# Hybrid decoder layer on 8 cores: gate-column loads issued by ScalarE, and a new order of work on ScalarE and VectorE in the head

## The edit

The two loads of the gate columns are issued by ScalarE after its first square, where SyncE had issued them after the fifth tile of x. VectorE copies the second norm row (the memory's) out of PSUM after the first tile's scaling, where it had done so in the third pass of the loop, and it takes the first key slot's low quarters ahead of `low` in passes 4 and 5. ScalarE runs `high(4)` ahead of the square of tile 6, copies the gates' second half ahead of the high part of slot 3, runs the first head's Silu of the keys ahead of the copy of unit 4, and copies the forget rows ahead of unit 5 and the values' first tap. VectorE splits slot 8 ahead of `m_tables`.

```diff
--- before.py
+++ after.py
@@ -494,11 +494,6 @@
                 place = s % RING
                 if s >= RING:
                     sp.wait_ge(S["unit_done"], last_unit(s - RING))
-                if kind == GATE:
-                    for first, col in ((G_A, R_GA * GH), (M_I, R_MI * GH)):
-                        sp.dma_start(gate_w[:, :, col:col + 2 * GH], w_cols[:, :, first:first + 2 * GH])\
-                            .then_inc(w_loaded[place], 16)
-                    return
                 if kind in (GK, MK):
                     for i, first in enumerate((G_K, G_V) if kind == GK else (M_K, M_V)):
                         sp.dma_start(w_raw[:, place, :, i * P:(i + 1) * P],
@@ -539,7 +534,6 @@
                 sp.dma_start(at[:, :], g.rearrange("(a d) -> a d", a=1)).then_inc(S[row], 16)
             for i in range(5):
                 x_tile(i)
-            load(0)
             x_tile(5)
             load(1)
             x_tile(6)
@@ -799,11 +793,16 @@
                     st[0] += 1
 
             square(0)
+            for first, col in ((G_A, R_GA * GH), (M_I, R_MI * GH)):
+                act.dma_start(gate_w[:, :, col:col + 2 * GH], w_cols[:, :, first:first + 2 * GH]).then_inc(w_loaded[0], 16)
             square(1)
             for i in range(NC):
+                if i == 4:
+                    high(i)
                 if i + 2 < NC + 1:
                     square(i + 2)
-                high(i)
+                if i != 4:
+                    high(i)
                 if i == 2:
                     split_hi(0)
                 if i == 3:
@@ -816,8 +815,8 @@
             act.wait_ge(S["tiny"], 64)
             act.activation(a_exp[:, :], a_exp[:, :], ACT.Exp).then_inc(S["gate_ea"], 1)
             high(NC)
+            advance(3)
             split_hi(3)
-            advance(3)
 
             def first_tap(h, b):
 
@@ -867,13 +866,13 @@
             act.activation(tab[:, 0:GH, T_E:T_L + 1, :].rearrange("p h k c -> p k h c"),
                            ps[:, 3, 0:3 * 48].rearrange("p (k h c) -> p k h c", k=3, h=GH), ACT.Exp)\
                 .then_inc(S["gate_exp"], 1)
+            conv_gate(0, 0)
             advance(5)
-            conv_gate(0, 0)
             keys(0)
+            act.wait_ge(S["gate_rows"], 1)
+            turned_rows(f_rows[:, :])
             advance(6)
             first_tap(0, 1)
-            act.wait_ge(S["gate_rows"], 1)
-            turned_rows(f_rows[:, :])
             advance(7)
             act.wait_ge(S["gate_rows"], 2)
             turned_rows(m_rows[:, 1:SEQ + 1])
@@ -1097,8 +1096,12 @@
             dve.tensor_copy(g_rows[:, 1, :], ps[:, 2:4, :].rearrange("p a b -> p (a b)")).then_inc(S["g_kept"], 1)
             dve.wait_ge(S["g_kept"], 1)
             scale(0)
+            dve.wait_ge(S["g_sent"], 2)
+            dve.tensor_copy(g_rows[:, 0, :], ps[:, 0:2, :].rearrange("p a b -> p (a b)")).then_inc(S["g_kept"], 1)
             for i in range(NC):
                 scale(i + 1)
+                if 4 <= i < 6:
+                    lo_quarters(QUARTERS + (2, 4)[i - 4])
                 low(i)
                 if i == 6:
                     dve.wait_ge(S["tiny"], 64)
@@ -1107,11 +1110,6 @@
                         .then_inc(S["gate_bias"], 1)
                 if i == 2:
                     split_lo(0)
-                if i == 2:
-                    dve.wait_ge(S["g_sent"], 2)
-                    dve.tensor_copy(g_rows[:, 0, :], ps[:, 0:2, :].rearrange("p a b -> p (a b)")).then_inc(S["g_kept"], 1)
-                if 4 <= i < 6:
-                    lo_quarters(QUARTERS + (2, 4)[i - 4])
             dve.wait_ge(S["params_turned"], 1)
             dve.tensor_copy(params[:, 0:PARAMS], ps[:, 3, 0:PARAMS]).then_inc(S["params_out"], 1)
             scale(NC + 1)
@@ -1393,8 +1391,8 @@
                     new_values(0)
                     inverted(0)
                     split_lo(7)
+                    split_lo(8)
                     m_tables()
-                    split_lo(8)
                     split_lo(9)
                     x_most()
                     masked_back(0)
```

## The computation

```python
hn = rms_norm(h_res, norm_g)                       # x is 1024 tokens x 1024
proj = hn @ w_in                                   # q, k, v, gates a and b, z; then the mLSTM and memory columns
qkv = silu(causal_depthwise_conv(concat([g_q, g_k, g_v]), conv_w))      # 4 taps, 6 heads of 128
ck = l2_normalize(ck)                              # keys of a head
g_log = -exp(a_log) * softplus(g_a + dt_bias); beta = sigmoid(g_b)      # the gate columns, 4 groups of 6
o_gdn = gated_delta_rule(cq, ck, cv, g_log, beta)  # chunked, with a triangular inverse
h_ml = mlstm_chunkwise(mq, mk, mv, m_i + i_bias, log_sigmoid(m_f + f_bias))
kv = rms_norm(mem, mem_norm_g) @ w_mem_kv          # 256 memory tokens, 4 heads
out = rms_norm(x + concat([o_gdn, h_ml, o_mem]) @ w_out, final_norm_g)
```

## The kernel as it stood

| | before |
|---|---|
| median of 3 runs | 586.11 us (585.71 to 588.97) |
| span of the profiled execution, slowest core (its own device time isn't among the numbers left) | 583.1 us |
| spans of the 8 cores | 576.4 to 583.1 us |
| busy share of TensorE / VectorE / ScalarE / GpSimd | 94% / 67% / 53% / 8% |
| chain that ended last: TensorE / VectorE / DMA / ScalarE | 71% / 15% / 5% / 5% |
| granted TensorE clock, mean of the slowest core | 0.990 |

### Its profile

The page is one execution under the profiler, slowest core; times in us unless marked ns, Lnnn a source line. Parts: engine busy times, 40 slices in busy tenths (PEclk is TensorE's granted clock), DMA queues, the critical chain, the costliest instruction groups (busy, mean ns, idle before and its releaser), DMA issues.

```text
span 583.1 us, 11983 instructions; the slowest of 8 cores (576.4 to 583.1 us)
## 1 busy us (share of the span) xinstructions
PE 546.7 (94%) x4883; PEld 493.7 (85%) x4883; DVE 390.5 (67%) x987; ACT 310.0 (53%) x646; POOL 45.6 (8%) x76
## 2 busy tenths in 40 slices
PE   6799989999999999999999999999999999998974
PEld 3567789888999888998899988899888998997864
DVE  3876498727536798447974678655789647766784
ACT  4767564327546166561755716368164763456332
POOL 4411100000001001010010100011000110000001
PEclk9998999999999999999999999999999999998998
DMA  7852054730701525200250053400434302414620
GB/s 187 233 168 74 0 154 145 201 98 2 217 1 30 146 60 147 74 1 13 79 146 2 3 153 81 141 6 2 145 87 125 100 1 72 136 31 146 216 73 36
DMA packets 75576, 54.40 MB, mean 93 GB/s; under 512 B 16561, under 2 KB 73728, under 8 KB 75522
## 3 DMA queue, kind: packets, MB, share of 16 engines
q1 hardware_dynamic: 75378, 53.38, 32.4%
q10 hardware_dynamic: 144, 0.26, 0.1%
HBM read 52.32 MB, written 1.31 MB: 92 GB/s over the span
## 4 chain that ended last, share of the span: by engine, by line
PE 71%; DVE 15%; DMA 5%; ACT 5%; issue 3%; SPq 0%; POOL 0%; POOLq 0%; DVEq 0%; ACTq 0%
PE ps L1602 27%; PE ps L1596 24%; DVE w_lo L1058 6%; PE ps L2022 3%; ACT w_hi L743 2%; PE ps L1753 2%; PE ps L1617 2%; DMA w_raw<-in_w_in 2%; DMA x_in<-in_x 2%; PE ps L2035 1%; PE ps L2001 1%; PE ps L2008 1%; DVE block_step L1358 1%; DVE ex L1242 1%; PE ps L1901 1%
## 5 line engine op out<-in xcount | busy, mean ns | idle before, releaser
L1602 PE MATMUL ps<-w_hi,xn_hi 128*128 128x256 f32 x512 | 152.0, 297 | 0.1
L1602 PE MATMUL ps<-w_lo,xn_hi 128*128 128x256 f32 x512 | 147.9, 289 | 0.0
L1602 PE MATMUL ps<-w_hi,xn_lo 128*128 128x256 f32 x512 | 147.7, 288 | 0.0
L1058 DVE TENSOR_TENSOR w_lo<-w_raw,w_hi 128x512 fp32r<-128x512 f32 x172 | 111.5, 683 | 10.3 <-ACT w_hi L743 9.8
L1602 PEld LDWEIGHTS ps<-w_hi,xn_hi 128*128 128x128 f32 x512 | 97.4, 190 | 1.4 <-DVE w_lo L1058 0.8
L1602 PEld LDWEIGHTS ps<-w_lo,xn_hi 128*128 128x128 f32 x512 | 97.5, 190 | 0.3
L1602 PEld LDWEIGHTS ps<-w_hi,xn_lo 128*128 128x128 f32 x512 | 97.3, 190 | 0.6
L1596 PE MATMUL ps<-xn_hi,w_hi 128*128 128x512 f32 (+1 forms) x240 | 90.4, 377 | 1.4 <-DVE w_lo L1058 1.4
L1596 PE MATMUL ps<-xn_lo,w_hi 128*128 128x512 f32 (+1 forms) x240 | 89.7, 374 | 0.0
L1596 PE MATMUL ps<-xn_hi,w_lo 128*128 128x512 f32 (+1 forms) x240 | 89.7, 374 | 0.0
L743 ACT ACTIVATE w_hi<-w_raw 128x2048 fp32r<-128x2048 f32 (+1 forms) x44 | 82.3, 1876 | 7.2 <-DMA w_raw<-in_w_out 5.3
(11 more groups left out here) (330 smaller groups left out, 1041.5 us busy)
## 6 DMA issues: line engine op xcount, KB each, us to landing
w_raw<-in_w_in SPq DMA_DIRECT2D x19, 1024.0 KB, 6.3
w_raw<-in_w_in SPq DMA_DIRECT2D x24, 512.0 KB, 5.4
x_in<-in_x SPq DMA_DIRECT2D x8, 512.0 KB, 9.3
w_raw<-in_w_mem_kv SPq DMA_DIRECT2D x4, 1024.0 KB, 7.8
w_raw<-in_w_out SPq DMA_DIRECT2D x8, 512.0 KB, 4.5
w_raw<-in_w_out SPq DMA_DIRECT2D x4, 640.0 KB, 4.8
x_in<-in_mem SPq DMA_DIRECT2D x2, 512.0 KB, 5.4
w_raw<-in_w_out SPq DMA_DIRECT2D x4, 256.0 KB, 4.9
```

Of the source, the lines that this page charges most:

```text
L1058: ins = dve.tensor_tensor(low, w_raw[at], w_hi[at].bitcast(F32), ALU.subtract)
L1602: return pe.matmul(dst, (xh, xh, xl)[term][:, k, :], (wh, wl, wh)[term][:, k, :], start=(j == 0), stop=(j == UNIT - 1))
```

## Measured

Faster: a run takes 1.2% less time than it did.

The changed kernel took 581.35 us, the median of 9 runs, against 586.23 us for the kernel before in as many. The ratio is 0.9883, with a 95% interval of 0.9853 to 0.9912: 6.9 us less of 586.2 us (5.2 to 8.6 us). One of the nine runs after took 631.33 us because one die ran at a lower granted clock (about 0.85 to 0.89), and the ratio leaves it out. The change makes the kernel faster, by more than was forecast.

What follows compares the result with a forecast made beforehand. TensorE was taken to bound the kernel nearly everywhere behind the head. Closed gaps 4.8 plus row copy 1.2 minus gate loads 0.7 gave 5.3 us, taken as 4.5 us: 581.6 us, range 579.4 to 585.4 us.

Steps and rivals of the forecast that it cites:

- That a microsecond won ahead of a TensorE-bound stretch is kept: Behind the head TensorE hardly waits for anyone, so an earlier start or closed gap should reach the end almost whole.
- other waits that would open: Moved work shifts other waits and VectorE's chain for head 0's inverse may hand part back: 5.3 us taken as 4.5 us.
- The sum of the four waits, 4.8 us: TensorE's gaps in the first 110 us: forget rows 1.6, keys' Silu 1.3, slot's low part 1.1 of 1.4, gate copy 0.5 us.
- SyncE's hold of 6.67 us makes the key slot late: In the head, gate loads hold SyncE; ScalarE's 1.57 us idle for the key slot should mostly vanish, overlapping the copy's gain.
- VectorE's 1.22 us row copy leaves the chain of tiles: In the head, the copy moves to where VectorE idles; counted as 1.2 us won.
- 0.7 us for the gate loads' packets among the tiles: In the head, ScalarE pays for the issues and small packets compete with tiles 1 to 4: 0.7 us taken off.
- The feared other side: In the head, issues hold ScalarE 6.67 us, tiles come 4 to 6 us late, about 589 us; slower by over 0.5%: 0.06.

## Looking back

### Why the prediction was right in direction and too low

The forecast was 581.6 us, 4.5 us less than before, with a range of 579.4 to 585.4 us. The ratio measured with the change is 0.9883 (0.9853 to 0.9912), 6.9 us less, which is 579.3 us and just under that range; the plain median of the runs was 581.35 us. So the direction was right, and the size was too small.

**The main cause.** TensorE is busy 94% of the kernel's span. Behind the head's waits for tiles, up to 110 us, it had four short waits: 0.5 us for the gates' copy, 1.3 us for the Silu of the keys, 1.6 us for the forget rows, and 1.1 us for a weight slot's low part (of 1.4 us in two). The reordering of ScalarE's and VectorE's programs closed all four. With the four moves that aim at these waits alone (the gates' copy ahead of slot 3's high part, the Silu ahead of unit 4's copy, the forget rows ahead of unit 5's, slot 8's split ahead of the tables) the kernel ran at a ratio of 0.9895 (0.983 to 0.996), 6.1 us less. The whole change with the gate loads left on SyncE ran at 0.9882 (0.9843 to 0.9921), like the change itself. The four closed waits, and the clock that came with one of them, are the main cause of the gain.

**That a microsecond won ahead of a TensorE-bound stretch is kept.** This held. In the profile, the median of the eight cores came to the memory scores (at 105 us) 5.95 us earlier than before, and to the level 6 products of head 0, 40 us on, still 5.95 us earlier. The forecast took 0.8 us off for other waits that would open. Some did: from 80 to 110 us four cores (1, 2, 5 and 6) now wait 0.5 to 0.8 us, and core 3 waits 2.9 us, for a weight slot's low part or a copy of ScalarE, because the faster stream reaches weight slots that have only just landed.

**The sum of the four waits, 4.8 us: the term that failed by size.** It priced the gates' wait at its 0.5 us of idle time and the clock behind it at nothing. Behind that wait, five of eight cores fell to half clock (1.2 GHz) for 3.4 us and lost 1.7 us more. With the gates' copy moved alone, the fall was gone on all eight cores, and each ran 17.8 us from the gates' transposes to the keys', where before three had taken this and five had taken 19.4 to 19.5 us. With only this copy put back into the changed kernel, it was back on five cores, and the median core came 1.9 us later to the level 6 products than with the whole change. So this wait was worth 0.5 us on three cores and 2.2 us on five. The granted clock of the stretch behind the gap has no term in the forecast's sum. For a core that had the fall, 1.7 us on top of 4.5 us makes 6.2 us, inside the measured interval of 5.2 to 8.6 us. The other waits gave no more than their idle time. Without the fall, the stretch from the gates' transposes to the keys' went from 17.8 to 16.4 us on every core, which is the Silu's 1.3 us. From the turning of the forget rows to the memory scores, which holds the waits of 1.6 and 1.1 us, the median core won 1.9 us (from 42.4 to 40.5 us) and not 2.7 us; the three cores without new waits (0, 4 and 7) took 39.5 to 39.6 us and won the whole 2.7 us.

**How much of the time is clock.** A core's span times its mean granted clock is a rough estimate of its span at full clock (rough, as TensorE also waits while its clock is down); the rest is the clock's share. On the mean of the eight cores the kernel before has 575.1 us and 6.0 us (24 runs), and beside it the change with the gate loads left on SyncE has 571.1 us and 4.1 us (8 runs). By this estimate 4.0 us came from closed waits, near the 4.5 us of the forecast, and 1.9 us from the clock; on the slowest core of each run it is 3.7 and 3.4 us. The one fall behind the gates' gap, 1.7 us on about half of the cores, is about half of the 1.9 us. Where the rest came from isn't shown: falls also stand in the head and, on some cores of every kernel, behind 520 us.

**SyncE's hold of 6.67 us makes the key slot late: this step failed.** The forecast held that, with the gate loads issued by ScalarE, ScalarE's idle 1.57 us for the key slot would mostly vanish. On the slowest cores the load was issued 5.2 us earlier (at 9.32 us after, 14.48 us before), but its second half took 12.8 us to land instead of 9.1 us, and ScalarE idled 1.61 us for it, and 1.67 us more for the gate columns themselves. Two things ate the gain. The 6.67 us was the longest hold of the eight cores (3.9 to 6.7 us), and most of it lay beside another wait of SyncE: the sixth tile goes into the first tile's buffer, which VectorE has scaled only at about 9 us, and with the gate loads gone SyncE stood 4.8 us for that. And the load, which did go out some 3 to 5 us earlier, landed at 21.0 to 22.7 us on the eight cores where it had landed at 20.9 to 24.1 us. On the median core the slot's high part started at 22.3 us instead of 22.5 us. The DMA engines were 90% busy from 9 to 24 us before, and 96% after. So the earlier issue mostly joined a queue of bytes. With the loads moved alone, the ratio was 0.999 (0.996 to 1.002). The Trainium skill, "DMA: Bandwidth & Descriptors", section "Issuing engines are not separate DMA queues", says that transfers of every issuing engine run on the same 16 DMA engines, so that a second issuer saves only the time of issuing; this case agrees, with its 0.999.

**VectorE's 1.22 us row copy leaves the chain of tiles: forecast to win 1.2 us.** At the start of the stream this was sized well; that it reaches the end isn't shown. With the head's order changed alone, the first gate product came 1.1 us earlier and the level 6 products 0.75 us in one profile; the ratio was 0.9971, with an interval (0.9940 to 1.0002) that includes no change. The forecast set this gain against 0.7 us for the gate loads' packets among the tiles. With the loads moved alone the first product did come 0.7 us later, and the stream had made this up by the gates' transposes (44.75 us against 45.2 us before). So neither term can be seen in the time.

**The feared other side**, ScalarE held by the issues as SyncE had been, did not come: the two issues took 1.92 us on the slowest core (1.3 to 2.4 us on the eight) where they had taken 6.67 us, and ScalarE was waiting for a tile of x meanwhile.

What stays open: the parts don't add up to the microsecond. 6.9 us by the ratio and 5.95 us by one profile's median core agree within the interval, and the time is that of the slowest of eight cores. The split among the waits for the Silu, the forget rows and the weight slot is read from the profile's stretches and wasn't measured with each move alone. The 1.9 to 2.0 us that single profiles show for the loads, or for the gates' copy, within the whole change are not seen in the ratios.

### What to carry to other kernels

Where one engine is busy nearly all the time, list its few waits and look which work of another engine stands ahead of the work that it waits for; moving that work behind can pay the whole wait, as on three cores here; on the others the faster stream met new waits of 0.5 to 2.9 us. Price each wait with the granted clock of the stretch behind it, core by core, because here a gap of 0.5 us cost 1.7 us more on five of eight cores. Before an earlier DMA issue is counted as a gain, look at what else the issuing engine would wait for (a buffer, here), and at the DMA engines' busy share between the issue and the landing: at 90% and more, the transfer here took longer.

### What the runs showed of the hardware

- A wait of 0.5 us, with 16 small transposes right behind it (1.96 us), was followed by a fall of TensorE from 2.4 to 1.2 GHz for 3.4 us on 16 of 32 profiled cores, and with the wait closed and the same transposes in place on 0 of 32. Cores of one execution, with the same program, differed in this.
- On some cores of every kernel the clock also fell, at a time between 522 and 557 us, mostly for 3.4 us each. On the slowest core after it was half for about 14 us, with TensorE busy for 13.95 of 15 us in that stretch, while another core with the same program kept 1.00.
- The same two loads of 48 KB each held SyncE's queue for 6.67 us behind five tiles of x (3.9 to 6.7 us over the eight cores), and ScalarE's queue, which had nothing ahead of them, for 1.92 us (1.3 to 2.4 us).
- A load of two halves of 512 KB that was issued at 12.5 to 14.5 us before and at 9.0 to 9.7 us after landed at 20.9 to 24.1 us before and at 21.0 to 22.7 us after (eight cores each), with the DMA engines 90% and 96% busy on the slowest cores.
